# FoX/mLSTM hybrid block on eight cores: the mLSTM output projection gets split weights for half of its columns

**Profiler page.** The page is one execution under the profiler, slowest core; times in us unless marked ns, Lnnn a source line. Parts: engine busy times, 40 slices in busy tenths (PEclk is TensorE's granted clock), DMA queues, the critical chain, the costliest instruction groups (busy, mean ns, idle before and its releaser), DMA issues.

```text
span 390.2 us, 5050 instructions; the slowest of 8 cores (385.3 to 390.2 us)
## 1 busy us (share of the span) xinstructions
PE 384.1 (98%) x1968; PEld 313.3 (80%) x1968; DVE 257.4 (66%) x311; ACT 211.3 (54%) x263; POOL 64.6 (17%) x59
## 2 busy tenths in 40 slices
PE   6999999999999999999999999999999999999997
PEld 5888868888888889988887888987567888888885
DVE  2560040384799414858448987568778999999973
ACT  3667360731132253124176966367649998787860
POOL 0141532001202022088004630100000000000000
PEclk9999999999999999999999999999999999999999
DMA  6999721507101114560313656899999999999921
GB/s 182 313 347 330 215 73 13 210 12 156 39 23 50 54 54 161 140 213 0 110 56 132 248 193 261 317 283 308 342 363 297 329 332 338 340 328 324 350 120 54
DMA packets 29447, 78.15 MB, mean 200 GB/s; under 512 B 9012, under 2 KB 10268, under 8 KB 29424
## 3 DMA queue, kind: packets, MB, share of 16 engines
q1 hardware_dynamic: 22984, 76.31, 58.9%
q10 hardware_dynamic: 5912, 0.95, 1.5%
q0 software_dynamic: 528, 0.57, 0.7%
HBM read 77.17 MB, written 0.59 MB: 199 GB/s over the span
## 4 chain that ended last, share of the span: by engine, by line
PE 94%; DVE 2%; DMA 1%; ACT 1%; issue 0%; SPq 0%; DVEq 0%; ACTq 0%
PE PS L524 7%; PE PS L525 7%; PE PS L523 7%; PE PS L995 5%; PE PS L997 5%; PE PS L996 5%; PE PS L614 4%; PE PS L536 4%; PE PS L615 4%; PE PS L537 4%; PE PS L538 4%; PE PS L622 4%; PE PS L869 4%; PE PS L858 3%; PE PS L860 3%; PE PS L859 3%
## 5 line engine op out<-in xcount | busy, mean ns | idle before, releaser
L1093 ACT ACTIVATE W_hi<-W_raw 128x1024 fp32r<-128x1024 f32 x113 | 116.0, 1056 | 63.3 <-PE PS L525 18.8
L504 DVE TENSOR_TENSOR W_lo<-W_raw,W_hi 128x1024 fp32r<-128x1024 f32 x104 | 124.4, 1237 | 38.4 <-ACT W_hi L1093 38.1
L523 PE MATMUL PS<-W_hi,actT_hi 128*128 128x512 f32 x128 | 50.2, 392 | 0.0
L525 PE MATMUL PS<-W_hi,actT_lo 128*128 128x512 f32 x128 | 49.8, 389 | 0.0
L524 PE MATMUL PS<-W_lo,actT_hi 128*128 128x512 f32 x128 | 49.8, 389 | 0.0
L504 POOL TENSOR_TENSOR W_lo<-W_raw,W_hi 128x1024 fp32r<-128x1024 f32 x9 | 23.2, 2577 | 100.8 <-ACT W_hi L1093 100.7
L995 PE MATMUL PS<-W_hi,h_hi 128*128 128x512 f32 x80 | 32.0, 401 | 0.0
L997 PE MATMUL PS<-W_hi,h_lo 128*128 128x512 f32 x80 | 31.2, 390 | 0.0
L996 PE MATMUL PS<-W_lo,h_hi 128*128 128x512 f32 x80 | 31.1, 389 | 0.0
L525 PEld LDWEIGHTS PS<-W_hi,actT_lo 128*128 128x128 f32 x128 | 24.0, 188 | 5.0
L523 PEld LDWEIGHTS PS<-W_hi,actT_hi 128*128 128x128 f32 x128 | 24.0, 188 | 4.9
(11 more groups left out here) (251 smaller groups left out, 680.9 us busy)
## 6 DMA issues: line engine op xcount, KB each, us to landing
W_raw<-w_slots SPq DMA_DIRECT2D x125, 512.0 KB, 10.0
xT<-x_by_dim SPq DMA_DIRECT2D x6, 512.0 KB, 12.8
X_first<-x SPq DMA_DIRECT2D x5, 512.0 KB, 18.3
X_more<-x SPq DMA_DIRECT2D x3, 512.0 KB, 19.2
xT<-x_by_dim SPq DMA_DIRECT2D x3, 256.0 KB, 7.1
W_raw<-w_slots SPq DMA_DIRECT2D x2, 256.0 KB, 6.0
rstd_bc<-rstd_row ACTq DMA_DIRECT2D x1, 512.0 KB, 3.7
x_own<-x SPq DMA_DIRECT2D x1, 512.0 KB, 13.1
```

Source lines behind the costliest of these rows:

```text
L504: return engine.tensor_tensor(lo, raw(n), hi.bitcast(F32), ALU.subtract)
L523: pe.matmul(PS[:, t, :], actT_hi[:, k, tok], hi[:, cols], start=k == 0, stop=False)
L525: last = pe.matmul(PS[:, t, :], actT_lo[:, k, tok], hi[:, cols], start=False, stop=k == KT - 1)
L1093: act.activation(parts(n)[0], raw(n), ACT.Copy).then_inc(hi_set, 1)
```

**Old kernel.**

| | us |
|---|---|
| median of 3 runs | 389.12 |
| lowest, highest | 389.06, 389.91 |
| the profiled execution | 392.04 |
| span of its slowest core (core 4) | 390.2 |
| spans of the other seven cores | 385.3 to 387.2 |

**Computes.**

```python
def hybrid_mixer(x, ...):
    ...
    yb = (head_layer_norm(hb, g_mlstm_h) * jax.nn.sigmoid(ob.astype(jnp.float32))).astype(x.dtype)
    merged = jax.nn.sigmoid(ga) * (ya @ w_fox_out) + jax.nn.sigmoid(gb) * (yb @ w_mlstm_out)
    return merged @ w_o

x = x + hybrid_mixer(x, ...)
x = x + swiglu_ffn(x, g_ffn, w_gate, w_up, w_down)     # D_MODEL 1024, D_FF 2816, all float32
```

**Modification.** Columns 0 to 511 of the four `ml` slots are now also split. The 512-column halves of two raw slots are packed into one place of the ring ("pair"), two pairs in all; ScalarE makes the high parts with two 128x512 activations a pair, GpSimd the low parts with two 128x512 subtractions a pair. The transposed activation is taken from PSUM three times: `ybT_hi` (ScalarE, fp32r), `ybT_lo` (VectorE), `ybT` (ScalarE, float32). TensorE does the first half in twelve fp32r matmuls, ordered all high-high, all low-high, all high-low, and the second half whole as before. ScalarE's order becomes: pair 0, `fox` slot 3, pair 1, `ybT_hi`, `wo` slot 0, `ybT`, `wo` slot 1, the gate.

```diff
+ML_PAIRS = {N_SLOTS: (FIRST["ml"], FIRST["ml"] + 1), N_SLOTS + 1: (FIRST["ml"] + 2, FIRST["ml"] + 3)}
 SPLIT = [n for n in range(N_SLOTS) if n not in WHOLE]
+SPLIT[SPLIT.index(FIRST["wo"]):SPLIT.index(FIRST["wo"])] = list(ML_PAIRS)
...
+HI_COUNT[N_SLOTS], HI_COUNT[FIRST["fox"] + 3] = HI_COUNT[FIRST["fox"] + 3], HI_COUNT[N_SLOTS]
...
 def _on_pool(n):
+    if n in ML_PAIRS:
+        return True
...
+            def ml_half(k, act_t, part):
+
+                pair, i = N_SLOTS + k // 2, k % 2
+                return pe.matmul(PS[:, 4, :], act_t[:, k, :], parts(pair)[part][:, i * BLOCK:(i + 1) * BLOCK],
+                                 start=part == 0 and act_t is ybT_hi and k == 0, stop=part == 1 and k == ML_KT - 1)
+
             pe.wait_ge(ybT_set, 1)
-            for c in range(2):
-                for k in range(ML_KT):
-                    n = FIRST["ml"] + k
-                    if c == 0:
-                        pe.wait_ge(raw_in[RAW_AT[n]], 16 * RAW_TIMES[n])
-                    elif k == ML_KT - 2:
-                        turn_mix(0)
-                    last = whole_half(n, k, ybT, 4, c, k == 0, k == ML_KT - 1)
-                    if c == 1:
-                        last.then_inc(whole_used, 1)
-                if c == 0:
-                    last.then_inc(ml_mm, 1)
+            for k in range(ML_KT):
+                if k % 2 == 0:
+                    pe.wait_ge(hi_set, HI_COUNT[N_SLOTS + k // 2])
+                ml_half(k, ybT_hi, 0)
+            pe.wait_ge(ybT_lo_set, 1)
+            for k in range(ML_KT):
+                ml_half(k, ybT_lo, 0)
+            for k in range(ML_KT):
+                if k % 2 == 0:
+                    wait_split(pe, N_SLOTS + k // 2)
+                last = ml_half(k, ybT_hi, 1)
+                if k == 1:
+                    last.then_inc(slot_used, 1)
+            last.then_inc(slot_used, 1)
+            pe.wait_ge(ybT_set, 2)
+            for k in range(ML_KT):
+                if k == ML_KT - 2:
+                    turn_mix(0)
+                whole_half(FIRST["ml"] + k, k, ybT, 4, 1, k == 0, k == ML_KT - 1).then_inc(whole_used, 1)
...
+            def ml_pair_hi(pair):
+
+                wait_used(act, SPLIT[SPLIT_BEFORE[ORDER[pair]]])
+                for i, n in enumerate(ML_PAIRS[pair]):
+                    act.wait_ge(raw_in[RAW_AT[n]], 16 * RAW_TIMES[n])
+                    last = act.activation(parts(pair)[0][:, i * BLOCK:(i + 1) * BLOCK], raw(n)[:, 0:BLOCK], ACT.Copy)
+                last.then_inc(hi_set, 1)
...
+            ml_pair_hi(N_SLOTS)
             split_hi(FIRST["fox"] + 3)
+            ml_pair_hi(N_SLOTS + 1)
             act.wait_ge(yb_turn, 1)
+            act.activation(ybT_hi[:].rearrange("p k t -> p (k t)"), PS[:, 6, :], ACT.Copy).then_inc(ybT_set, 1)
+            split_hi(FIRST["wo"])
+            act.wait_ge(ybT_lo_set, 1)
             act.activation(ybT[:].rearrange("p k t -> p (k t)"), PS[:, 6, :], ACT.Copy).then_inc(ybT_set, 1)
-            for n in range(FIRST["wo"], FIRST["wo"] + 2):
-                split_hi(n)
+            split_hi(FIRST["wo"] + 1)
             fill_gate(4)
...
             lo(FIRST["fox"] + 3)
+            dve.wait_ge(ybT_set, 1)
+            dve.tensor_tensor(ybT_lo[:].rearrange("p k t -> p (k t)"), PS[:, 6, :],
+                              ybT_hi[:].rearrange("p k t -> p (k t)").bitcast(F32), ALU.subtract).then_inc(ybT_lo_set, 1)
...
                 if c == 0:
-                    dve.wait_ge(ml_mm, 1)
+                    wait_used(dve, N_SLOTS + 1)
...
+            for pair, slots in ML_PAIRS.items():
+                hi, low = parts(pair)
+                pool.wait_ge(hi_set, HI_COUNT[pair])
+                for i, n in enumerate(slots):
+                    cols = slice(i * BLOCK, (i + 1) * BLOCK)
+                    last = pool.tensor_tensor(low[:, cols], raw(n)[:, 0:BLOCK], hi[:, cols].bitcast(F32), ALU.subtract)
+                last.then_inc(lo_p, 1)
```

More of the change, by code:

```diff
@@ L345, in hybrid_block @@
                 state = sb("state", [P, ML_HEADS, ML_DIM + 1], where=merge)
-                sb("sw_", [P, 2 * TT * P - ML_HEADS * (P + ML_DIM + 2)], where=merge)
+                sb("sw_", [P, 2 * TT * P - ML_HEADS * (P + ML_DIM + 2) - ML_WIDTH], where=merge)
+                ybT_lo = sb("ybT_lo", [P, ML_KT, P], F32R, where=merge)
                 yfT_hi = sb("yfT_hi", [P, FOX_KT, P], F32R, where=merge)
@@ L349, in hybrid_block @@
                 ybT = sb("ybT", [P, ML_KT, P], where=merge)
+                ybT_hi = sb("ybT_hi", [P, ML_KT, P], F32R, where=merge)
             with ExitStack() as ffn:
@@ L461, in hybrid_block @@
         kT_hi_set, kT_lo_set = sem("kT_hi_set"), sem("kT_lo_set")
-        ml_mm, down_mm = sem("ml_mm"), sem("down_mm")
+        down_mm = sem("down_mm")
         c_stored, bias_set = sem("c_stored"), sem("bias_set")
@@ L476, in hybrid_block @@
         fox_mm = sem("fox_mm")
-        yb_turn, ybT_set, mix_set, mix_turn, mT_hi_set, mT_lo_set = (sem("yb_turn"), sem("ybT_set"), sem("mix_set"), sem("mix_turn"),
+        yb_turn, ybT_set, ybT_lo_set, mix_set, mix_turn, mT_hi_set, mT_lo_set = (sem("yb_turn"), sem("ybT_set"), sem("ybT_lo_set"), sem("mix_set"), sem("mix_turn"),
                                                             sem("mT_hi_set"), sem("mT_lo_set"))
```

**After the run.** The kernel now needs 1.3% more time.

The changed kernel is slower. Its median is 394.82 us over 6 runs against 389.31 us for the kernel before, and the ratio is 1.0132 with a 95% interval of 1.0098 to 1.0165, which is 5.1 us (3.8 to 6.4). The forecast was 388.4 us with a range of 387.8 to 389.4.

What follows compares the result with a forecast made beforehand. The prediction took TensorE to bound the kernel, with added work on other engines fitting into waits. It summed 389.12 us less 0.68 to about 388.4 us, range 387.8 to 389.4.

Steps and rivals of the forecast that it cites:

- TensorE bounds the kernel: TensorE works through projection and feed-forward part without gaps, so what it saves early moves the end if suppliers keep up.
- Twelve fp32r matmuls save 0.68 us against four float32 ones: In the projection, four halves changed from whole to split matmuls go from 3.44 us to 2.76, saving 0.68 us.
- ScalarE's 2.2 us of high parts fit into its idle time: Ahead of the turned activation ScalarE idles 2.33 us, so they just fit; last FoX high part moves back about 1.1 us.
- GpSimd's low parts would be there in time: Ahead of the projection, at about 2.4 us a pair: ready about 272.2 and 274.7, wanted from about 275.1 and 275.5.
- VectorE's chain keeps its durations: Ahead of the merge, one added operation of about 0.68 us meets 2.30 us idle; the 4.0 us chain keeps step with TensorE.
- The forecast's own way to a slower end: ScalarE's high parts too long or GpSimd disturbing VectorE: FoX slot and low parts 1.3 us late, about 389.9 us; slower 0.16.

**Why the forecast of 388.4 us was wrong.**

The main cause of the slower time is that GpSimd's four subtractions ran beside a chain of VectorE on which TensorE waits, and held it up for 3.0 us; the standing still then cost TensorE its clock on five of eight cores of the profiled run, for 1.4 to 2.8 us more. Point by point:

- **TensorE bounds the kernel: right.** In the kernel before, TensorE was busy for 17.76 of the 18 us ahead of the projection, and what it was made to wait there came out at the end: with twelve matmuls put into its waits, which took the loss of clock away, the kernel was 2.9 us slower (1.6 to 4.2), where 3.0 us of waiting less the 0.7 us saved is 2.3.
- **Twelve fp32r matmuls save 0.68 us against four float32 ones: right.** With GpSimd's work cut to 32 of 512 columns, and all else as changed, the stretch from the last FoX slot to the first `w_o` matmul went from 9.03 to 8.32 us, and within 0.03 us of that on every core. The whole kernel then took 0.9981 of the time before (0.9954 to 1.0008), which is too wide to show 0.7 us by itself.
- **ScalarE's 2.2 us of high parts fit into its idle time: right.** The high part of the last FoX slot was ready at 267.78 us and VectorE took it at 269.96.
- **GpSimd's low parts would be there in time: right, and the wrong question.** All four subtractions were done at 273.39 us, though they took 6.47 us and not the 4.8 that were counted; TensorE's first weight load for a matmul with a low part began at 276.98. The forecast asked when GpSimd would be done and not whom it would hold up meanwhile.
- **VectorE's chain keeps its durations: this step failed.** The forecast gave VectorE 0.68 us for one operation more, inside its idle time, and nothing for the others; its sum had no term for a hold-up. With GpSimd at work from 266.92 to 273.39 us, the four operations that scale `hb` (128x128 each) took 2.10 us instead of 1.11, the product `yb` 1.66 instead of 0.69, and the low part of the last FoX slot 2.29 instead of 1.22: 3.0 us in all. Nothing else of the change is needed for it: the kernel before with four such subtractions on GpSimd, into a tile that nobody reads, took 1.0172 of its time (1.0130 to 1.0214), and the changed kernel with the low parts on VectorE took 0.9990 (0.9967 to 1.0012). The Trainium skill, in "SBUF — State Buffer", section "Who interferes with whom", says that a VectorE instruction with two SBUF inputs contends with a GpSimd instruction that reads SBUF, through an exclusive lock, and in its section "Summary: rules for kernel authors" that the one that issues second blocks fully until the first finishes. The trace agrees: `yb` and the FoX low part have two SBUF inputs and were stretched, `ybT_lo` with one operand in PSUM kept its 0.68 us under the same GpSimd work. The first of these sections has `tensor_scalar` among the operations that can contend too, in a mode that takes both ports, when their operands meet the conditions; `hb` is one and was stretched, but no run shows in which mode it ran.
- **The forecast's own way to a slower end named this and priced it too low.** It gave late FoX and low parts, with ScalarE too long or VectorE disturbed by GpSimd, 1.3 us and the time 389.9 us (388.4 plus 1.3 is 389.7). It had only lateness in mind and stopped at TensorE's standing still.
- **The clock was left out: the second failure.** TensorE stood still for 1.50 us, did 0.66 us of transposes, and stood still for 1.55 us. After that, five of eight cores ran for some microseconds at the lower of its two levels, 1.2 instead of 2.4 GHz: fp32r matmuls 0.43 us apart instead of 0.23, as the chains of waits show.

The windows of the changed kernel show it on core 0 (us, then busy us and instructions of TensorE, weight loads, VectorE, ScalarE and GpSimd, then granted clock, DMA share, GB/s):

```profile
255.00:273.00 18.00, 14.95 (x67) 11.93 (x67) 17.44 (x25) 15.16 (x28) 6.08 (x4) 1.00 1.00 313
273.00:281.00 8.00, 8.00 (x27) 5.46 (x26) 4.46 (x6) 4.79 (x6) 0.40 (x1) 0.79 0.77 260
```

TensorE is busy 14.95 of the first 18 us, where the kernel before had 17.76, and in the 8 us behind them it is granted 0.79 of its clock. What that costs can be read core by core as the stretch from the last FoX slot to the first `w_o` matmul. In the chains of waits of cores 4 and 2 (start us, us, what):

```profile
270.10 0.50 PE PS L865
...
271.77 2.75 PE PS L943 x12
...
278.46 0.39 PE PS L865
```
```profile
270.69 0.80 PE PS L865
...
273.62 4.21 PE PS L943 x12
...
281.77 0.42 PE PS L865
```

Core 4 kept its clock and took 8.36 us; core 2, with a mean of 0.991, took 11.08; the four others with 0.996 took 9.70 to 9.93. Since the metric is the slowest core, a loss that any one core may have is paid in nearly every execution: in each of the five counted runs of the changed kernel, five to eight cores had a mean clock below 0.997 and at least one had 0.991, and in four of the five the slowest core was one with 0.991. With TensorE kept busy in the two waits, every core of the profiled run kept a clock of 1.000, and the kernel took 1.0074 of the time before (1.0040 to 1.0109) instead of 1.0132. The Trainium skill ("TensorE: Matmul & The Clock Gate", "What's actually happening") says that a gate sets the array's clock by how busy it has been, with 1.2 GHz as the idle level; the trace agrees, with 0.43 us at the lower level and 0.23 at the upper.

The sum with the terms that were missing: +3.0 us for VectorE's stretched chain, -0.7 us for the split half, +2.8 us for the clock on the worst core (11.08 less 8.32), which is +5.1 us; measured were 5.1 (3.8 to 6.4). In the profiled run the slowest core was core 0, with 9.93 us in that stretch, so the clock's term is 1.6 us and the sum +3.9; that run took 393.26 us, 3.95 above the median before. Why some cores lose their clock and others not stays open: all eight waited alike, about 1.50 and 1.55 us, three kept it, and in other runs it was other cores.

The row that should have warned is in the trace of the kernel before, at its beginning (timeline, start us, us, engine, what):

```profile
54.72 5.72 POOL L504 TENSOR_TENSOR W_lo<-W_raw,W_hi 128x1024 fp32r<-128x1024 f32 x2 [9.07 <-ACT W_hi L1093]
56.18 2.00 DVE L504 TENSOR_TENSOR W_lo<-W_raw,W_hi 128x1024 fp32r<-128x1024 f32 x1 [1.82 <-ACT W_hi L1093]
```

There VectorE's subtraction meets GpSimd's and takes 2.00 us where 1.22 is usual, and one of GpSimd's takes 3.27 instead of 2.40. The maximum of GpSimd's row was read ahead of the result as a risk for GpSimd alone; here it is that of a collision that costs both sides.

**What to carry to other kernels.**

Before work goes to an idle GpSimd, look at what VectorE does in the same microseconds: if that lies on the chain, price each VectorE operation that meets GpSimd's run as one GpSimd operation longer (here 1.0 us at each of three meetings, with subtractions of about 1.3 us or more), and look in the trace for operations of both engines that overlap and are longer than their median. Here 2.6 us of work fitted into VectorE's own idle time at no cost, while the same work on GpSimd cost 5 us. A new wait of TensorE is to be priced with the matmuls behind it at the lower clock as well, and on eight cores with the unluckiest of them.

**What the runs showed of the hardware.**

- A VectorE operation can be held up for about the length of a whole GpSimd operation, whatever its own size. Beside 128x512 subtractions on GpSimd, operations of 0.34, 0.69 and 1.22 us (128x128, 128x512 and 128x1024) each took 1.0 to 1.1 us longer. An operation with one operand in PSUM kept its 0.68 us.
- The loss depends on how the operations happen to meet: on most cores one of four 128x128 `hb` operations was held up and the four took 2.1 us instead of 1.11, but with two of them held up they took 3.17, and with three of them 4.33. GpSimd pays as well: one of its four subtractions took 2.15 us on the cores where `hb` took 2.08, and none more than 1.28 us on the core where it took 4.33.
- After two waits of 1.5 us with 0.66 us of transposes between them the granted clock was down on five of eight cores; with six matmuls in each of these waits it was 1.000 on all eight in the profiled run, and 0.995 on one core in one of nine runs.
